# Softmax attention: VectorE joins a tile between the two bias adds of the next one and copies finished outputs behind the second

**Profiler page.** The page is one execution under the profiler, slowest core; times in us unless marked ns, Lnnn a source line. Parts: engine busy times, 40 slices in busy tenths (PEclk is TensorE's granted clock), DMA queues, the critical chain, the costliest instruction groups (busy, mean ns, idle before and its releaser), DMA issues. The chain is left out here.

```text
span 2250.2 us, 29519 instructions
## 1 busy us (share of the span) xinstructions
PE 2136.8 (95%) x11276; PEld 1738.1 (77%) x11276; DVE 1570.3 (70%) x2298; ACT 812.9 (36%) x1132; POOL 944.2 (42%) x720
## 2 busy tenths in 40 slices
PE   6999998799999999999999999999997999999997
PEld 4887887588777888888787786788876787777876
DVE  6775515898768888888778776868996636764343
ACT  4104432577324434334423223205215313432331
POOL 0212332631243888888646555111000021788720
PEclk9999999899999999999999999899998999999999
DMA  7695732332423333333576773494367332111132
GB/s 273 228 332 152 205 112 76 122 116 83 151 61 126 106 128 128 114 130 119 210 247 220 238 235 145 158 311 134 134 189 253 129 115 108 57 38 57 57 124 82
DMA packets 155430, 337.74 MB, mean 150 GB/s; under 512 B 14038, under 2 KB 92790, under 8 KB 152184
## 3 DMA queue, kind: packets, MB, share of 16 engines
q1 hardware_dynamic: 152292, 330.75, 43.4%
q10 hardware_dynamic: 3000, 5.15, 0.7%
HBM read 259.52 MB, written 93.09 MB: 157 GB/s over the span
## 5 line engine op out<-in xcount | busy, mean ns | idle before, releaser
L282 POOL TENSOR_TENSOR w_lo<-w_staged,w_hi 128x1024 fp32r<-128x1024 f32 x26 | 64.6, 2485 | 381.3 <-ACT w_hi L232 381.2
L2338 POOL TENSOR_TENSOR w_lo<-w_staged,w_hi 128x1024 fp32r<-128x1024 f32 x33 | 85.0, 2577 | 245.2 <-ACT w_hi L2319 218.9
L232 ACT CAST w_hi<-w_staged 128x1024 fp32r<-128x1024 f32 (+1 forms) x33 | 33.8, 1024 | 215.9 <-DMA w_staged<-in_w_u 39.6
L3680 POOL TENSOR_TENSOR w_lo<-w_staged,w_hi 128x512 fp32r<-128x512 f32 x61 | 83.5, 1369 | 60.6 <-ACT w_hi L3676 60.6
L2319 ACT CAST w_hi<-w_staged 128x1024 fp32r<-128x1024 f32 x31 | 32.5, 1049 | 157.8 <-PE ps_in L2347 104.7
L2347 PE MATMUL ps_in<-h_hi,w_hi 128*128 128x512 f32 x272 | 87.2, 401 | 2.3 <-DVE h_lo L1928 2.3
L3676 ACT CAST w_hi<-ff_room 128x512 fp32r<-128x512 f32 x60 | 36.7, 612 | 134.6 <-POOL ff_room L3697 130.1
L2347 PE MATMUL ps_in<-h_lo,w_hi 128*128 128x512 f32 x272 | 85.3, 395 | 0.0
L3151 DVE CUSTOM_DVE_ANT_0 att_s<-ps_s,att_bias 128x1024 f32<-128x1024 f32 x64 | 75.8, 1222 | 10.1 <-PE ps_s L3051 6.3
L3384 POOL TENSOR_TENSOR ff_room<-s_par 128x480 f32<-128x480 f32 x32 | 40.0, 1249 | 101.4 <-PE ps_n L3425 54.3
L3125 ACT ACTIVATE att_s<-att_s,att_low 128x1024 f32<-128x1024 f32 x64 | 72.7, 1139 | 5.6 <-DVE att_low L3151 5.6
(11 more groups left out here) (816 smaller groups left out, 6983.7 us busy)
## 6 DMA issues: line engine op xcount, KB each, us to landing
w_staged<-in_w_ff SPq DMA_DIRECT2D x46, 512.0 KB, 3.6
x_in<-in_w_ada SPq DMA_DIRECT2D x16, 1024.0 KB, 7.3
scratch_bias<-scratch_line SPq DMA_DIRECT2D x32, 512.0 KB, 8.1
att_bias<-scratch_bias SPq DMA_DIRECT2D x32, 512.0 KB, 3.3
ada_w<-in_w_ada SPq DMA_DIRECT2D x8, 2048.0 KB, 11.0
scratch_x<-x SPq DMA_DIRECT2D x3, 4096.0 KB, 14.8
scratch_ff_a<-mixed SPq DMA_DIRECT2D x22, 512.0 KB, 2.9
ff_raw<-scratch_ff_a SPq DMA_DIRECT2D x20, 512.0 KB, 5.5
```

The source lines that it names most:

```text
L232: nc.scalar.copy(st.hi[i % 2][:, 0:widths[i]], st.staged[i % 2][:, 0:widths[i]]).then_inc(st.hi_ready, 1)
L282: nc.gpsimd.tensor_tensor(st.lo[i % 2][:, 0:widths[i]], st.staged[i % 2][:, 0:widths[i]], st.hi[i % 2][:, 0:widths[i]].bitcast(F32), ALU.s ...
L2338: nc.gpsimd.tensor_tensor(st.lo[i % 2][:, :], st.staged[i % 2][:, :], st.hi[i % 2][:, :].bitcast(F32), ALU.subtract).then_inc(st.split, 1)
L3680: self.nc.gpsimd.tensor_tensor(self.slot(self.st.lo, q, m), self.weights[m], self.slot(self.st.hi, q, m).bitcast(F32), ALU.subtract).then_ ...
```

**Timings so far.**

| quantity | value |
|---|---|
| median of 3 runs | 2252.49 us |
| profiled execution | 2251.95 us |
| its span, first to last instruction | 2250.2 us |
| PE busy over the span | 95% |
| DVE busy over the span | 70% |
| ACT, POOL busy over the span | 36%, 42% |
| mean granted TensorE clock | 0.979 of full speed |
| first bias add of the attention starts | 403.75 us |
| last bias add of the attention starts | 547.58 us |

**Reference program.**

```python
for each block of 128 queries and each of 4 heads:
    s = einsum(q_blk, k) * scale            # two maps, i = 0, 1
    s = s + bias                            # relative position bias, the same for both maps
    p = softmax(s, axis=-1)
    a = p[:, :, 0] - lam * p[:, :, 1]
    o = einsum(a, v)
o = rms_norm(o) * (1 - lambda_init)
```

**Patch.** DVE's loop turn n is reordered. Before, it was: both bias adds of tile n, the copy of output n - 3, the join of tile n - 1. Now it is: the first bias add of tile n, the join of tile n - 1, the second bias add of tile n, the copy of output n - 3. `add_bias` gets the number of the map as an argument, and its three waits stand before the first map alone. No instruction is added or removed, and no other engine's stream changes.

```diff
@@ -3142,12 +3142,13 @@
-            def add_bias(n):
-                dve.wait_ge(scored, n + 1)
-                dve.wait_ge(bias_loaded[n % 2], 16 * (n // 2) + 16)
-                if n >= 2:
-                    dve.wait_ge(joined, n - 1)
-                for i in range(2):
+            def add_bias(n, i):
+                if i == 0:
+                    dve.wait_ge(scored, n + 1)
+                    dve.wait_ge(bias_loaded[n % 2], 16 * (n // 2) + 16)
+                    if n >= 2:
+                        dve.wait_ge(joined, n - 1)
+                if i < 2:
                     nc.vector.tensor_tensor_reduce(e[n % 2][:, i, :], score_map(n, i), bias[n % 2][:, :], 1.0, 3.0e38,
                                                    ALU.add, ALU.min, low[:, n, i:i + 1]).then_inc(biased, 1)
@@ -3198,13 +3199,15 @@
             for n in range(N + 3):
                 if n < N:
-                    add_bias(n)
-                if n >= 3:
-                    take(n - 3)
+                    add_bias(n, 0)
                 if n == N:
                     mean(0)
                 if 1 <= n <= N:
                     join(n - 1)
+                if n < N:
+                    add_bias(n, 1)
+                if n >= 3:
+                    take(n - 3)
                 if n == N:
                     factor(0)
                     scale(0)
```

**Outcome.** The edit cost 1.2% of the run time.

| | before | changed |
|---|---|---|
| median | 2251.45 us (4 runs, 2245.42 to 2252.73) | 2280.87 us (4 runs, 2278.43 to 2281.66) |
| profiled execution: span | 2250.2 us | 2279.5 us |
| first bias add to the last placing of an output (L3114, in which ACT writes a head's outputs into `mixed`), both by their start | 403.75 to 567.1, 163.4 us | 402.21 to 591.1, 188.9 us |

The ratio is 1.0125, 95% interval 1.0109 to 1.0142: the changed kernel is slower by 1.25%, 24.5 to 32 us. Forecast was 2276.5, range 2268 to 2288.

The account below looks back on a forecast made before the run. PE set the pace at 4.45 us per tile, DVE close behind at 4.40. Terms + 19.5, + 1.7, + 0.5, + 4.4, - 1.7 made + 24.4 on 2251.95, 2276.3; with the median 0.5 above, forecast 2276.5, range 2268 to 2288.

Parts of the forecast that it names:

- The distance from a second bias add to the next first one: On DVE, waiting for PE's second half of the scores: 1.37 + 0.97 + 0.04, so 2.38 us.
- The period: Time per tile in the stage's steady turns: 5.26 us, set by the loop through PE and ACT, against 4.45 before.
- both loops: DVE's own loop with PE's second half, 5.19 us per tile; the loop through PE and ACT, 10.51 us per two tiles.
- the rival with 1.45: DVE's join keeps its 0.24 us when nothing waits; DVE's loop is 5.43, total 2281.5 to 2284; chance 0.10.
- The start and the 30 turns: Second bias adds of tiles 1 to 31: start + 1.7, steps + 19.5, slow clock + 0.5, POOL's holds + 4.4 us.
- the key casts: POOL's casts in tiles 3, 5, 7: up to 0.9 us each, not counted; with them the total is 27.0, time 2279.
- The two subtractions for the next stage: POOL's subtractions in tiles 8 and 9 hold DVE's join up to 2.2 us each, + 4.4 in all.
- The slow clock at the second half of tile 2: PE, after standing for about 3 us, computes that half at the lower clock: + 0.5 us.
- The tail: After the last bias add, ACT's copy of tile 29 starts earlier and everything to the end hangs on it: - 1.7 us.
- The clock rival: PE's idle gaps lower its clock, 8.9 us per affected tile; a quarter of tiles gives + 29, 2305; chance 0.07.
- The signs of being wrong: Period near 4.45 us, waits over 1.5 us, or something outside 403 to 600 us moving by over 1 us.
- The faster rival: The second half of the scores stays hidden, PE's 4.45 us per tile holds: - 6.5 us, 2245; chance 0.04.

Follow-up runs that it names:

- Run 2: Changed kernel with the output copy between the join and the second bias add instead of behind the latter: 2282.18 us, ratio 1.0136 to the kernel before.
- run 8: Changed kernel with PE's transposes ahead of its value product and the third score product left out: 2268.07 us.
- runs 6 to 8: Changed kernel without the third score product (2278.52 us), with PE's transposes ahead of its value product (2273.43 us), and with both (2268.07 us).
- run 3: Changed kernel with POOL's key splits and two subtractions waiting for DVE's join of the turn: 2277.18 us, ratio 1.0111 to the kernel before.
- run 7: Changed kernel with PE's transposes of tile n - 1 ahead of the value product of tile n - 2: 2273.43 us.
- run 9: Kernel before, DVE's order unchanged, with POOL's big subtractions waiting for DVE's join of the turn: 2248.09 us, ratio 0.9972.
- run 1: Kernel before with only the output copy moved behind the join, both bias adds still together: 2255.25 us, ratio 1.0017.
- run 10: Kernel before with the output copy behind the join and POOL's big subtractions waiting for the join: 2250.07 us, ratio 0.9981.

**Why the prediction was right, point by point.**

- **The distance from a second bias add to the next first one: right.** Forecast 1.37 + 0.97 + 0.04 = 2.38 us, measured 2.38. The waits were forecast at about 0.9 us per turn and measured at 0.94 to 0.95 in the steady turns. Run 2 shows that the distance is PE's, run 8 that it shrinks with the second half of the scores.
- **The period: right.** Forecast 5.26, measured 5.248; the alternation of 5.18 and 5.32 and runs 6 to 8 show both loops. The join's 1.21 for the case where nothing waits for it, which no row of before could show, was 1.20; the rival with 1.45 is out.
- **The start and the 30 turns: right as a sum, mis-sized in parts.** Forecast + 1.7 + 19.5 + 0.5 + 4.4 = + 26.1; measured + 2.3 for the distance from the first to the second bias add of tile 1 (3.47 against 1.15) and + 25.3 (163.6 - 138.3), so 27.6. The term mis-sized is POOL's: I counted nothing for the key casts, and each held a join to 1.95 us instead of 1.28, 3 x 0.67 = 2.0 us; the first of them is the 0.6 us that the start took over the forecast. Here it is in the changed kernel, with the second of the two subtractions:

```profile
407.98 1.05 POOL L3012 CAST att_k_hi<-kd 128x1024 fp32r<-128x1024 f32 x1
...
408.15 1.95 DVE L3163 SCALAR_TENSOR_TENSOR att_a<-att_s,att_ratio 128x1024 f32<-128x1024 f32 x1
...
444.33 2.36 POOL L3031 TENSOR_TENSOR w_lo<-w_staged,w_hi 128x1024 fp32r<-128x1024 f32 x1
444.49 3.27 DVE L3163 SCALAR_TENSOR_TENSOR att_a<-att_s,att_ratio 128x1024 f32<-128x1024 f32 x1
```

  The two subtractions for the next stage cost 1.8 and 2.0 where I had 2.2 each. The slow clock at the second half of tile 2 cost 0.7 (the next first bias add came after 3.05 us instead of 2.38, at a granted 0.50 in 411 to 414 us) where I had 0.5. By the rule of the Trainium skill (SBUF — State Buffer, "Who interferes with whom") taken strictly, the casts would hold DVE too, and the total is 27.0; the trace agrees with the rule and not with my choice to leave the casts out.
- **The tail: right.** Forecast - 1.7, measured 17.5 - 19.6 = - 2.1.
- **The stage**: forecast + 24.4, measured 27.6 - 2.1 = + 25.5. The other 4 us between the medians come from outside the stage, in which the forecast expected nothing and in which executions of unchanged code differ by up to 8 us.
- **The clock rival: right to reject for the steady turns.** 1.00 in both stretches with PE at 88 to 92% busy; I had forecast 85%, and PE stood idle for 0.46 to 0.60 us per turn rather than 0.8. The clock did dip near 442 us, where POOL's stall had made PE idle for 2.72 us: granted 0.58 in 442 to 446 us, where the value product took 3.27 us instead of 2.05. I had not priced that.
- **The signs of being wrong.** Two of them came up by their words. Some of DVE's waits for scores exceeded 1.5 us, but only in the first turns, where the clock was low (1.97 and 1.83 us at 406.55 and 413.07; the kernel before has one of 1.97 too); from 420 us on the longest was 1.3. And what lies outside the stage moved by 3.8 us, where I had allowed 1; that limit was finer than the 8 us by which unchanged code differs, so it could not tell anything.
- **The faster rival**: DVE would have had to get from a second bias add to the next first one in 1.64 us; it took 2.38. That it did free DVE of its 0.17 us self wait shows in the waits, and was worth nothing.

A thing I missed that did no harm: ACT's two casts lie on the loop that I had drawn myself. In the changed kernel only one join waited for an exponential in these turns, by 0.34 us; in run 3, without POOL's stalls, the wait behind the first cast was 1.01.

**What to carry to other kernels.**

When two engines hand a tile back and forth through one buffer, ask what stands, in the waiting engine's own stream, between the instruction that gives the buffer up and the one that wants it back: that is the cover that the other engine's work has. Moving 1.9 us of cover away cost 0.84 us in every tile here, though no instruction was added and the engine that moved was not the full one. Write the loop out from the trace, semaphore by semaphore, and add it up; then look at the next-longest loop too, since removing a stall only gains until that one binds (run 7 took 1.9 us out of the loop through ACT and gained 0.07 us per tile).

**What the runs showed that I had not expected.**

- A large POOL cast (128x1024, 1.05 us) holds a two-input VectorE join as a subtraction does: 1.95 us instead of 1.28, three times in the changed kernel. POOL's instruction is held in return: its next subtraction took 3.22 instead of 2.38 us (409.10), with the join, which had started first, running to 410.10. The bias adds, which read one operand from PSUM (`ps_s`), kept 1.21 to 1.23 us in all kernels, with POOL's work beside them or not.
- Letting POOL's big subtractions wait for the join gave 0.28% (run 9) without taking out any work.
- An output copy of 0.28 us on VectorE, placed behind a join that can be late, cost 3.4 us over the stage in run 1 (against the kernel before) and 2.5 in run 10 (against run 9), since the value product behind it waits for its place in PSUM: 6.7 and 4.3 us of such waits, against none.
